# A mixer's norm weight as a per-feature column, applied by ScalarE as it takes the transposed activations

## The chip, the cores and the metric

The kernel runs on one core of a Trainium2 chip. The metric is the time of one execution on the device in microseconds, the median of several. Four engines compute side by side, each with its own order of instructions: TensorE (PE in the profile; its weight loads are PEld), VectorE (DVE), ScalarE (ACT) and GpSimd (POOL). SyncE (SP), ScalarE and GpSimd also issue DMAs, each on a queue of its own; all queues share the core's 16 DMA engines.

## The reference

A trunk of four residual layers over x of 256 tokens by 1024 features, float32:

```
for layer in range(4):
    h = rmsnorm(x, mix_norm[layer])          # y = x * rsqrt(mean(x*x) + eps) * gain
    y = (hgrn2, dilated attention, retention)[layer % 3](h)
    x = x + y
    h = rmsnorm(x, ffn_norm[layer])
    x = x + peer(h)
```

`peer` computes queries from h, picks 16 of 128 x 128 experts for each of 8 heads by two top-16 searches, and adds `sum gelu(h . u[idx]) * gate * v[idx]`. A token so reads 128 rows of `pk_u` and 128 of `pk_v`, 4 KB each, which are gathered from HBM.

`mix_norm` is [4, 1024]. It multiplies the features of h before the mixer's first product, `h @ w_in`, and nothing else uses this h.

## The kernel before

The 256 tokens are two tiles of 128. A turn is one tile of one layer, so there are eight turns (T = 0 to 7). Each turn has a foreground (norm, mixer, residual, norm, queries and top-16) and a background of 256 beats (128 u rows for dot products, 128 v rows for the weighted sum). The foreground of turn T + 1 is laid into the background of turn T: every engine's program calls `at(beat)`, which emits the background up to that beat, and `beats_of` holds the beats at which each step of the foreground stands. Turn 0's foreground runs ahead of everything, with no background beside it.

GpSimd issues the gathers, one a beat: 128 rows of 4 KB (one for each token, 512 KB in all) into one of 16 slots of `ring`. It waits first for the indices of the turn and then for the slot to be used up (`row_free`). u rows are used by VectorE (L1214), v rows by TensorE with a diagonal of weights that ScalarE makes (L600, L936), and every fourth v row by VectorE (L1220).

SyncE issues x, ident and the weight panels, 2,048 KB each, into the two slots of `wring`, in the order `W_ORDER`; a panel waits until TensorE has worked off the panel two before it. For the first panels of the kernel that is the first, second, third panel of `hg_w_in`.

A norm goes so. VectorE sums the squares of x (L1248) and scales the sum, ScalarE takes the root (`root`, L981), VectorE its reciprocal, and `norm` writes hn = x * rstd * gain in one instruction (L1252). The gain is a tile of 128 x 1024 with the same row on each partition: `gain_m` for the mixers' norm and `gain_f` for the other. TensorE transposes hn in eight blocks of 128 x 128 into two halves of `TP` (`norm_turn`, L636); ScalarE copies each half of four blocks into `hT` (`norm_features`, `to_features`, L975), where the features lie on the partitions. The mixer's first products read `hT`.

`gain_m` is loaded on ScalarE's queue: layer 0's ahead of turn 0 as the first of three loads (L1160 to L1162, with the table of masks and `gain_f`), and those of layers 1 to 3 in `queries` of the odd turns (L1124), behind the queries' keys and the next layer's table.

`TP` has two slots, and `tp_uses` lists its uses in order, turn by turn; `TP_N` gives each use its slot and number, with which both sides wait. In turn 0 the `rows` use transposes 64 constant rows, after the norm's halves: TensorE waits there for all of GpSimd's eight small constant loads.

Of the kernel before, what the change touches and what calls it, by code (L numbers as in the profile page):

```python
# [8 lines left out]
I32 = mybir.dt.int32  # L9
U32 = mybir.dt.uint32  # L10
ALU = mybir.AluOpType
ACT = mybir.ActivationFunctionType
AX = mybir.AxisListType

P = 128
D = 1024
S = 256
TILES = S // P
KT = D // P
PANEL = 512  # L20
DEPTH = 4
# [3 lines left out]
LEVELS = [64, 32, 16, 8, 4, 2, 1]  # L25
# [182 lines left out]
def tp_uses(turn):  # L208

    kind, t = turn // TILES % 3, turn % TILES  # L210
    out = [("mix", 0), ("mix", 1)]
    if turn == 0:
        out += [("rows",)]
    if kind == 0:
        out += [("y", c) for c in range(2)]
    elif kind == 1:
        out += [("qk", j) for j in range(6)]
        out += [("prob", h, b) for h in range(HEADS) for b in range(t + 1)] + [("pv",), ("y", 0)]
    else:
        out += [("y", h) for h in range(RT_HEADS)]  # L220
    out += [("ffn", 0), ("ffn", 1)]
    for j in range(PAIRS):
        out += [("keys", j), ("score_q", j)]
    return out
# [108 lines left out]
def trunk(nc, A, out):  # L333
    ctx = ExitStack()
    with ctx:
        def sb(name, shape, dt=F32):
            return ctx.enter_context(nc.sbuf_tensor(name, shape, dt))
# [4 lines left out]
        def sem(name):  # L342
            return ctx.enter_context(nc.semaphore(name))
# [1 line left out]
        x = sb("x", [P, TILES, D])  # L345
        hn = sb("hn", [P, D])
        hT = sb("hT", [P, KT, P])
        gain_m = sb("gain_m", [P, D])
        gain_f = sb("gain_f", [P, D])
        ring = sb("ring", [P, RING, D])  # L350
        wring = sb("wring", [P, 2, KT * PANEL])
# [38 lines left out]
        consts_in = sem("consts_in")  # L390
        x_in = [sem(f"x_in{t}") for t in range(TILES)]
        atgain_in = sem("atgain_in")
        gain_m_in = sem("gain_m_in")
        gain_f_in = sem("gain_f_in")
        table_in = sem("table_in")
        keys_in = sem("keys_in")
# [103 lines left out]
        @block.sync  # L500
        def _(sp):

            sp.dma_start(x[:, 0, :], A["x"][0, 0:P, :]).then_inc(x_in[0], 16)
            sp.dma_start(ident[:, :], A["c_ident"]).then_inc(ident_in, 16)
            used = {}

            def source(name):

                turn, what, rest = name[0], name[1], name[2:]
                w_i, w_o = weights(turn // TILES)  # L510
                if what == "in":
                    wide = w_i[:, 0:4096] if turn // TILES % 3 == 1 else w_i
                    return wide.rearrange("(h k p) (n c) -> n h p k c", p=P, k=4, c=D)[rest[0], rest[1]]
                if what in ("last", "narrow"):
                    return w_i.rearrange("(k p) (n c) -> n p k c", p=P, c=PANEL)[rest[0] if rest else 8]
                if what == "query":
                    return A["pk_w_q"][turn // TILES].rearrange("(k p) (n c) -> n p k c", p=P, c=PANEL)[rest[0]]
                return w_o.rearrange("(h k p) c -> h p k c", p=P, k=4)[rest[0]]

            for n, name in enumerate(W_ORDER):  # L520
                slot, _ = W_N[name]
                if n >= 2:
                    whole = released_by(W_ORDER[n - 2])
                    if whole is None:
                        sp.wait_ge(half_used, used[W_ORDER[n - 2]])
                    else:
                        ps, use = PP_N[whole]
                        sp.wait_ge(pp_full[ps], use + 1)
                if released_by(name) is None:
                    used[name] = len(used) + 1  # L530
                kt = KT if name[1] in ("last", "narrow", "query") else 4
                dst = wring[:, slot, :].rearrange("p (k c) -> p k c", k=kt)
                sp.dma_start(dst, source(name)).then_inc(w_in[slot], 16)
                if n == 1:
                    sp.dma_start(x[:, 1, :], A["x"][0, P:S, :]).then_inc(x_in[1], 16)
            for t in range(TILES):
                sp.wait_ge(x_done, TURNS - 1 + t)
                sp.dma_start(out[0, t * P:(t + 1) * P, :], x[:, t, :]).then_inc(out_done, 16)
            sp.wait_ge(out_done, 32)
# [45 lines left out]
        def _(pe):  # L585
# [318 lines left out]
                queries(T, B)  # L904

            pe.wait_ge(ident_in, 16)
            foreground(0)
            for T in range(TURNS):
                now["turn"], now["beat"] = T, 0
# [7 lines left out]
        def _(act):  # L917
# [65 lines left out]
            def norm_features(T, what, B):  # L983

                at(B[what + "_root"])
                root(0, 1)
                at(B[what + "_take"])
                for half in range(2):
                    to_features((T, what, half), hT[:, 4 * half:4 * half + 4, :])

            def hgrn(T, B):
                t = T % TILES
# [120 lines left out]
            def queries(T, B):  # L1113
                l = T // TILES
                last = T % TILES == 1
                at(B["ffn_root"])
                act.wait_ge(rest_done, due(rest_done, 2))
                act.dma_start(KEYS, A["pk_keys"][l].rearrange("h c n d -> n (h c) d")).then_inc(keys_in, 16)
                if last and l + 1 < DEPTH:
                    kind = (l + 1) % 3  # L1120
                    cols = (len(LEVELS) * P, 3 * P * 3, 1536)[kind]
                    dst = table[:, 0:cols].bitcast(I32) if kind == 0 else table[:, 0:cols]
                    act.dma_start(dst, A[("c_levels", "c_window", "c_decay")[kind]]).then_inc(table_in, 16)
                    act.dma_start(gain_m[:, :], A["mix_norm"][l + 1:l + 2].to_broadcast([P, D])).then_inc(gain_m_in, 16)  # L1124
                norm_features(T, "ffn", B)
                if T == 0:
                    hidden(0)
                if last and l + 1 < DEPTH:
                    act.dma_start(gain_f[:, :], A["ffn_norm"][l + 1:l + 2].to_broadcast([P, D])).then_inc(gain_f_in, 16)
                for j in range(PAIRS):  # L1130
                    quads = slice(4 * j, 4 * j + 4)
                    if j == PAIRS - 1:
                        at(B["gate", 0])
                        exponents(T, 0)
                    at(B["query", j] + 3)
                    to_features((T, "keys", j), KEYST[:, quads, :])
                    at(B["query_take", j])
                    ps, free = take(T, "query", j)
                    act.activation(PQ[:, quads, :].rearrange("p c s -> p (c s)"), ps, ACT.Copy).then_inc(free, 1)
                    at(B["score_take", j])  # L1140
                    if j == LATE[0] and T:
                        act.wait_ge(idx_ready, T * PAIRS)
                    to_features((T, "score_q", j), scored(j))
                if T:
                    at(B["gate", 1])
                    exponents(T, 1)

            def foreground(T):
                B = beats_of(T)
                norm_features(T, "mix", B)  # L1150
                if T == 0:
                    act.wait_ge(trig_arg, due(trig_arg))
                    act.activation(sin_t[:, :], sin_t[:, :], ACT.Sin).then_inc(trig_ready, 1)
                    act.activation(cos_t[:, :], cos_t[:, :], ACT.Sin).then_inc(trig_ready, 1)
                    act.wait_ge(lb_arg, due(lb_arg))
                    act.activation(feat[:, 0:32], feat[:, 0:32], ACT.Exp).then_inc(lb_exp, 1)
                (hgrn, attention, retention)[T // TILES % 3](T, B)
                queries(T, B)

            act.dma_start(gain_m[:, :], A["mix_norm"][0:1].to_broadcast([P, D])).then_inc(gain_m_in, 16)  # L1160
            act.dma_start(table[:, 0:len(LEVELS) * P].bitcast(I32), A["c_levels"]).then_inc(table_in, 16)
            act.dma_start(gain_f[:, :], A["ffn_norm"][0:1].to_broadcast([P, D])).then_inc(gain_f_in, 16)  # L1162
            foreground(0)
            for T in range(TURNS):
                now["turn"], now["beat"] = T, 0
# [5 lines left out]
        def _(dve):  # L1171
# [73 lines left out]
            def norm(T, gain, gain_in, beat):  # L1245

                t = T % TILES
                do(dve.tensor_tensor_reduce(hn[:, :], x[:, t, :], x[:, t, :], 1.0, 0.0, ALU.mult, ALU.add,  # L1248
                                            stat[:, 0, 0:1]))
                inverse_root(0, 1, D, beat)  # L1250
                dve.wait_ge(gain_in, 16 * (T // TILES + 1))
                dve.scalar_tensor_tensor(hn[:, :], x[:, t, :], stat[:, 2, 0:1], gain[:, :],  # L1252
                                         ALU.mult, ALU.mult).then_inc(hn_ready, 1)
# [366 lines left out]
            def foreground(T):  # L1620
# [5 lines left out]
                    dve.wait_ge(x_in[T], 16)  # L1626
                if T:
                    dve.wait_ge(hp_ready, T)
                norm(T, gain_m, gain_m_in, B["mix_hn"])
                if T == 0:  # L1630
                    setup()
                (hgrn, attention, retention)[T // TILES % 3](T, B)
# [35 lines left out]
```

## Time and profile before

| what | value |
|---|---|
| time, median of 3 runs | 3449.14 us (3448.94 to 3452.71) |
| the profiled execution's own time | 3451.63 us |
| its span, first to last instruction | 3449.8 us |
| busy share of the span | PE 78%, DVE 70%, POOL 59%, ACT 20% |
| moved by DMA | 1353.23 MB, 392 GB/s over the span |
| mean granted clock of TensorE | 0.905 |

Times in the profile are microseconds from the start of the span; "L600" is line 600 of the kernel. A row of waits or of a timeline names after the arrow what ended the idle time. DMA queue q0 is GpSimd's, q1 SyncE's and q10 ScalarE's.

### The profile page before, as it was taken

The page shows a single profiled execution, that of the slowest core. Times are in us where ns is not written, and L with a number is a line of the kernel's source. Part 1 is how long each engine was busy: PE and PEld are TensorE (multiplying, and loading weights), DVE is VectorE, ACT ScalarE, POOL GpSimd, SP SyncE. Part 2 cuts the span into 40 slices and gives each one's busy share as a digit, 9 for nine tenths or more (in the row PEclk, how much of TensorE's full clock was granted, in tenths as well). Part 3 has the DMA queues.
Part 4 walks back from the last instruction along what each step waited for, and adds up shares of the span by engine and source line. Part 5 has one row for each costly group of instructions (what it writes and reads, how often), then busy time and mean ns, then how long its engine had stood idle before and what let it go on. Part 6 is the DMA issues. An engine that isn't in the chain of part 4 may idle for free.

```text
span 3449.8 us, 29414 instructions
## 1 busy us (share of the span) xinstructions
PE 2696.5 (78%) x9449; PEld 1463.9 (42%) x9449; DVE 2411.8 (70%) x5053; ACT 699.0 (20%) x1430; POOL 2042.5 (59%) x2062
## 2 busy tenths in 40 slices
PE   6868788777887888787887888878778787894657
PEld 5553444334533345543354433544335543451222
DVE  4488855976769776684566845668867588579764
ACT  2121311222112222111112111112222122221111
POOL 0056756557565675745657456564675647667776
PEclk9889999789988999899988899998989899997899
DMA  6499999999999999999999999999999999999999
GB/s 215 174 406 409 409 399 408 409 406 409 400 403 409 403 405 401 408 409 408 402 397 409 406 404 408 392 409 406 395 398 406 409 408 401 400 379 410 373 407 378
DMA packets 387031, 1353.23 MB, mean 392 GB/s; under 512 B 35344, under 2 KB 35584, under 8 KB 386880
## 3 DMA queue, kind: packets, MB, share of 16 engines
q0 software_dynamic: 295280, 1074.26, 78.7%
q1 hardware_dynamic: 85648, 262.22, 19.6%
q10 hardware_dynamic: 5952, 14.88, 1.3%
q8 instruction: 78, 1.28, 0.2%
q14 instruction: 73, 0.60, 0.0%
HBM read 1350.17 MB, written 1.05 MB: 392 GB/s over the span
## 4 chain that ended last, share of the span: by engine, by line
DMA 46%; PE 22%; DVE 16%; POOL 10%; issue 5%; ACT 0%; DVEq 0%; SPq 0%; POOLq 0%; PEldq 0%
DMA ring<-in_pk_v,idx 34%; PE VA L600 12%; DMA ring<-in_pk_u,idx 10%; POOL ring L579 10%; DVE ring L1214 6%; PE PP L661 3%; PE PP L712 2%; PE PP L682 2%; PE PP L667 1%; DMA wring<-in_pk_w_q 1%; DVE acc L1220 1%; DMA wring<-in_hg_w_in 1%; DVE nidx L1483 1%; DVE small L1483 1%; PE PP L688 1%
## 5 line engine op out<-in xcount | busy, mean ns | idle before, releaser
L600 PE MATMUL VA<-ring,diag 128*128 128x512 f32 x3072 | 1571.7, 653 | 550.1 <-DMA ring<-in_pk_v,idx 525.3
L1214 DVE CUSTOM_DVE_ANT_0 ring<-ring,HP 128x1024 f32<-128x1024 f32 x1024 | 1230.7, 1218 | 614.5 <-DMA ring<-in_pk_u,idx 600.2
L579 POOL DMA_INDIRECT ring<-in_pk_v,idx x1024 | 1019.2, 995 | 795.3 <-PE VA L600 445.7
L579 POOL DMA_INDIRECT ring<-in_pk_u,idx x1024 | 1017.4, 994 | 599.1 <-issue 251.9
L600 PEld LDWEIGHTS VA<-ring,diag 128*128 128x128 f32 x3072 | 590.8, 204 | 1368.6 <-DMA ring<-in_pk_v,idx 728.0
L1220 DVE SCALAR_TENSOR_TENSOR acc<-ring,act_v,acc 128x1024 f32<-128x1024 f32 x256 | 328.8, 1284 | 244.4 <-DMA ring<-in_pk_v,idx 237.8
L936 ACT ACTIVATE diag<-ident,act_v 128x128 f32<-128x128 f32 x768 | 282.2, 395 | 1012.8 <-PE VA L600 838.8
L682 PE MATMUL PP<-wring,hT 128*128 128x512 f32 x704 | 326.2, 618 | 17.9 <-DMA wring<-in_at_w_in 15.3
L661 PEld LDWEIGHTS PP<-hT,wring 128*128 128x128 f32 x2048 | 239.9, 194 | 34.7 <-issue 22.2
L661 PE MATMUL PP<-hT,wring 128*128 128x128 f32 x2048 | 241.0, 277 | 7.2 <-DMA wring<-in_pk_w_q 4.1
L688 PE MATMUL PP<-hT,wring 128*128 128x128 f32 x1536 | 200.7, 298 | 49.9 <-DMA wring<-in_hg_w_in 31.9
L682 PEld LDWEIGHTS PP<-wring,hT 128*128 128x128 f32 x704 | 141.1, 201 | 203.0 <-issue 180.7
L688 PEld LDWEIGHTS PP<-hT,wring 128*128 128x128 f32 x1536 | 198.5, 214 | 58.9 <-DMA wring<-in_hg_w_in 27.5
L975 ACT ACTIVATE fg<-TP 128x512 f32<-128x512 f32 (+1 forms) x83 | 46.9, 566 | 503.4 <-PE TP L636 481.7
L712 PE MATMUL PP<-wring,fg 128*128 128x512 f32 x288 | 128.4, 600 | 1.5 <-issue 1.5
L636 PE MATMUL TP<-ident,hn 128*128 128x128 f32 x128 | 27.8, 389 | 83.2 <-DVE hn L1252 83.2
L712 PEld LDWEIGHTS PP<-wring,fg 128*128 128x128 f32 x288 | 55.4, 193 | 71.1 <-issue 71.1
L1214 DVE DVE_READ_ACCUMULATOR2_ANT act_v<- 128x1 f32 x1024 | 84.1, 82 | 0.0
L744 PE MATMUL PP<-fg 128*128 128x128 f32 x448 | 65.6, 308 | 17.8 <-DVEq L1189 17.8
L744 PEld LDWEIGHTS PP<-fg 128*128 128x128 f32 x448 | 63.1, 220 | 35.8 <-DVEq L1189 27.2
L928 ACT ACT_TABLE_LOAD x51 | 65.4, 1283 | 0.9
L636 PEld LDWEIGHTS TP<-ident,hn 128*128 128x128 f32 x128 | 23.0, 205 | 96.8 <-DVE hn L1252 82.8
(206 smaller groups left out, 1684.7 us busy)
## 6 DMA issues: line engine op xcount, KB each, us to landing
wring<-in_hg_w_in SPq DMA_DIRECT2D x32, 2048.0 KB, 14.4
wring<-in_pk_w_q SPq DMA_DIRECT2D x32, 2048.0 KB, 19.7
wring<-in_rt_w_in SPq DMA_DIRECT2D x24, 2048.0 KB, 14.1
wring<-in_at_w_in SPq DMA_DIRECT2D x18, 2048.0 KB, 15.1
wring<-in_hg_w_out SPq DMA_DIRECT2D x8, 2048.0 KB, 14.0
ring<-in_pk_u,idx POOLq DMA_INDIRECT x1024, 17.5
ring<-in_pk_v,idx POOLq DMA_INDIRECT x1024, 17.9
wring<-in_rt_w_out SPq DMA_DIRECT2D x8, 2048.0 KB, 14.3
```

The costliest lines, as they stand in the source:

```text
L579: pool.indirect_dma_start(ring[:, r, :], None, src, bass.IndirectOffsetOnAxis(ap=idx[:, turn % TILES, n:n + 1], axis=0), element_offset=tu ...
L600: last = pe.matmul(VA[:, c * PANEL:(c + 1) * PANEL], diag[:, (done - 1) % DIAGS, :], ring[:, beat % RING, c * PANEL:(c + 1) * PANEL], star ...
L661: last = pe.matmul(ps[:, o * P:(o + 1) * P], w[:, k, o * P:(o + 1) * P], hT[:, k, :], start=(k == 0), stop=(k == KT - 1))
L682: last = pe.matmul(ps, hT[:, 4 * half + k, :], w[:, k, b * PANEL:(b + 1) * PANEL], start=(half == 0 and k == 0), stop=(half == 1 and k == ...
L688: last = pe.matmul(ps[:, o * P:(o + 1) * P], w[:, k, c:c + P], hT[:, 4 * half + k, :], start=(half == 0 and k == 0 and o == 0), stop=(half ...
L712: last = pe.matmul(ps, y[:, 4 * half + k, :], w[:, k, b * PANEL:(b + 1) * PANEL], start=(half == 0 and k == 0), stop=(half == halves - 1 a ...
L744: last = pe.matmul(ps[:, j * P:(j + 1) * P], HE[n % 3][:, c:c + P], HE[n % 3][:, c:c + P], start=True, stop=True)
L928: act.activation(act_v[:, t, mine_], act_v[:, t, mine_], ACT.Gelu).then_inc(gelu_ready, 1)
L936: act.activation(diag[:, (done - 1) % DIAGS, :], ident[:, :], ACT.Copy, scale=act_v[:, t, n:n + 1]).then_inc(diag_ready, 1)
L1214: dve.tensor_tensor_reduce(ring[:, r, :], ring[:, r, :], HP[:, :], 1.0, 0.0, ALU.mult, ALU.add, act_v[:, t, n:n + 1]).then_inc(u_used, 1)
L1220: dve.scalar_tensor_tensor(acc[:, :], ring[:, r, :], act_v[:, t, n:n + 1], acc[:, :], ALU.mult, ALU.add).then_inc(vd_used, 1)
L1483: step(dve.max_index(out_i[:, c, lo], out_v[:, c, lo], src[:, c, :]))
```

## The change

- The loads of `gain_m` and the tile itself are gone.
- `mix_norm` is loaded once as 32 rows of 128 features (`mix_rows`, 16 KB) on SyncE's queue, behind x and ident and ahead of the first weight panel. TensorE transposes it as its first work, and ScalarE copies the result into `mix_gain`, 128 x 32: one column for each layer and feature block. This takes one more use of `TP` at the head of turn 0, so that the slots of turn 0's other uses change over.
- `norm` for the mixers multiplies x by rstd alone, in another form of instruction.
- ScalarE takes the mixers' hT in eight copies of 128 x 128, each with a column of `mix_gain` as scale, in place of two of 128 x 512. The other norm is as it was.
- The first loads of the mask table and of `gain_f` stand no longer at the head of ScalarE's order, but behind the take of turn 0's hT.

```diff
@@ tp_uses @@
     if turn == 0:
-        out += [("rows",)]
+        out = [("mix_rows",)] + out + [("rows",)]
@@ trunk @@
-        gain_m = sb("gain_m", [P, D])
+        mix_rows = sb("mix_rows", [DEPTH * KT, P])
+        mix_gain = sb("mix_gain", [P, DEPTH * KT])
@@ SyncE @@
             sp.dma_start(ident[:, :], A["c_ident"]).then_inc(ident_in, 16)
+            sp.dma_start(mix_rows[:, :], A["mix_norm"].rearrange("l (k p) -> (l k) p", p=P)).then_inc(mix_rows_in, 16)
@@ TensorE @@
             pe.wait_ge(ident_in, 16)
+            pe.wait_ge(mix_rows_in, 16)
+            turn_to((0, "mix_rows"), [mix_rows[:, :]])
             foreground(0)
@@ ScalarE, norm_features @@
                 for half in range(2):
-                    to_features((T, what, half), hT[:, 4 * half:4 * half + 4, :])
+                    if what == "ffn":
+                        to_features((T, what, half), hT[:, 4 * half:4 * half + 4, :])
+                        continue
+                    slot, use = TP_N[T, what, half]
+                    act.wait_ge(tp_full[slot], use + 1)
+                    for i in range(4):
+                        g = T // TILES * KT + 4 * half + i
+                        last = act.activation(hT[:, 4 * half + i, :], TP[:, slot, i * P:(i + 1) * P], ACT.Copy,
+                                              scale=mix_gain[:, g:g + 1])
+                    last.then_inc(tp_free[slot], 1)
@@ ScalarE, queries @@
-                    act.dma_start(gain_m[:, :], A["mix_norm"][l + 1:l + 2].to_broadcast([P, D])).then_inc(gain_m_in, 16)
@@ ScalarE, foreground @@
                 norm_features(T, "mix", B)
                 if T == 0:
+                    act.dma_start(table[:, 0:len(LEVELS) * P].bitcast(I32), A["c_levels"]).then_inc(table_in, 16)
+                    act.dma_start(gain_f[:, :], A["ffn_norm"][0:1].to_broadcast([P, D])).then_inc(gain_f_in, 16)
@@ ScalarE, head @@
-            act.dma_start(gain_m[:, :], A["mix_norm"][0:1].to_broadcast([P, D])).then_inc(gain_m_in, 16)
-            act.dma_start(table[:, 0:len(LEVELS) * P].bitcast(I32), A["c_levels"]).then_inc(table_in, 16)
-            act.dma_start(gain_f[:, :], A["ffn_norm"][0:1].to_broadcast([P, D])).then_inc(gain_f_in, 16)
+            slot, use = TP_N[0, "mix_rows"]
+            act.wait_ge(tp_full[slot], use + 1)
+            act.activation(mix_gain[:, :], TP[:, slot, 0:DEPTH * KT], ACT.Copy).then_inc(tp_free[slot], 1)
+            act.wait_ge(tp_free[slot], use + 1)
@@ VectorE, norm @@
+                if gain is None:
+                    dve.tensor_scalar(hn[:, :], x[:, t, :], stat[:, 2, 0:1], None, ALU.mult).then_inc(hn_ready, 1)
+                    return
@@ VectorE, foreground @@
-                norm(T, gain_m, gain_m_in, B["mix_hn"])
+                norm(T, None, None, B["mix_hn"])
```

## Rows read from the trace of the kernel before

**Rows 1.** the page, its 40 slices: DMA share in tenths, GB/s

```profile
DMA  6499999999999999999999999999999999999999
GB/s 215 174 406 409 409 399 408 409 406 409 400 403 409 403 405 401 408 409 408 402 397 409 406 404 408 392 409 406 395 398 406 409 408 401 400 379 410 373 407 378
```

**Rows 2.** table by stages, 200 to 500 us; DMA share, GB/s last

```profile
200.00:500.00 300.00, 233.09 (x877) 130.86 (x876) 240.17 (x475) 71.93 (x133) 187.21 (x186) 0.91 1.03 407
```

**Rows 3.** GpSimd's waits: us in total, times, longest

```profile
POOL ring L579 <- PE VA L600: 450.5, 239, 7.6
...
POOL ring L579 <- DVE idx L1534: 163.7, 1, 163.7
```

**Rows 4.** the page's DMA issues: count, KB each, median us to landing

```profile
ring<-in_pk_v,idx POOLq DMA_INDIRECT x1024, 17.9
```

**Rows 5.** the chain that ended last, first 60 us: start, duration

```profile
1.66 18.31 DMA wring<-in_hg_w_in
...
20.11 8.74 PE PP L688 x64
...
28.86 7.66 DMA wring<-in_hg_w_in
...
36.56 14.57 PE PP L688 x128
```

**Rows 6.** timeline, first 60 us: start, duration, engine, line

```profile
10.65 0.60 ACT L975 ACTIVATE hT<-TP 128x512 f32<-128x512 f32 x1 [2.79 <-PE TP L636]
11.50 0.60 ACT L975 ACTIVATE hT<-TP 128x512 f32<-128x512 f32 x1 [0.26 <-PE TP L636]
...
14.06 0.37 PE L636 MATMUL TP<-ident,rows 64*128 64x64 f32 x1 [2.60 <-DMA fg<-in_c_inv_at]
...
25.47 0.17 DVE L1617 TENSOR_SCALAR lb<-lb 128x8 f32<-128x8 f32 x1
...
32.44 0.60 ACT L1009 ACTIVATE fg<-PP 128x512 f32<-128x512 f32 x1 [7.83 <-PE PP L688]
...
57.98 0.74 DVE L1350 COPY_PREDICATED fg<-table,PP 128x512 f32<-128x512 int32 x1 [0.23 <-PE PP L744]
```

**Rows 7.** the page's DMA queues: packets, MB, share

```profile
q10 hardware_dynamic: 5952, 14.88, 1.3%
```

**Rows 8.** DMA queues in 0:10 (three rows), 0:16, 10:16, 16:20 us

```profile
DMA packets 987, 2.77 MB, mean 277 GB/s; under 512 B 130, under 2 KB 322, under 8 KB 987
...
q1 hardware_dynamic: 456, 1.28, 37.8%
q10 hardware_dynamic: 374, 1.33, 36.8%
...
q1 hardware_dynamic: 759, 2.51, 49.3%
...
DMA packets 565, 1.63 MB, mean 271 GB/s; under 512 B 141, under 2 KB 187, under 8 KB 565
...
q1 hardware_dynamic: 407, 1.61, 98.6%
```

**Rows 9.** the weight ring's first two loads, first 20 us

```profile
L533 SPq DMA_DIRECT2D wring<-in_hg_w_in x2: 426/757/1088, 1.7 to 2.1; - x2
...
DMA to landing us min/median/max: 18.3/20.6/22.9
```

**Rows 10.** groups by form, VectorE's and ScalarE's: busy us, mean ns

```profile
L1252 DVE SCALAR_TENSOR_TENSOR hn<-x,stat,gain_m 128x1024 f32<-128x1024 f32 x8 | 10.3, 1285 | 0.3
...
L1290 DVE TENSOR_SCALAR fg<-fg 128x1024 f32<-128x1024 f32 x4 | 2.8, 694 | 0.1
...
L936 ACT ACTIVATE diag<-ident,act_v 128x128 f32<-128x128 f32 x768 | 282.2, 395 | 1012.8 <-PE VA L600 838.8 <-DVE act_v L1200 173.5
```

**Rows 11.** timeline of two later stretches, 604:616 and 1030:1046

```profile
608.65 1.97 PE L636 MATMUL TP<-ident,hn 128*128 128x128 f32 x8 [7.52 <-DVE hn L1252]
...
1037.12 3.61 ACT L936 ACTIVATE diag<-ident,act_v 128x128 f32<-128x128 f32 x12 [1.64 <-DVE act_v L1200]
```

More of the change, by code:

```diff
@@ L392, in trunk @@
         atgain_in = sem("atgain_in")
-        gain_m_in = sem("gain_m_in")
+        mix_rows_in = sem("mix_rows_in")
         gain_f_in = sem("gain_f_in")
```

## The prediction, made before the change was run

> **What bounds the kernel now.** I read the forty slices of the page first [rows 1]. The DMA row stands at 9 in all but the first slice and the rate near 400 GB/s from the third slice on: the reader is to see that two stretches with different limits follow each other, a short one without expert gathers and a long one in which the DMA engines never rest. The table by stages says the same with a number: 407 GB/s at a DMA share of 1.03 [rows 2]. GpSimd's waits show where the border is and who waits behind it [rows 3]: 163.7 us once for the first indices, then 450.5 us in 239 waits for TensorE to free a ring row. A v gather lands 17.9 us after its issue [rows 4], and at 407 GB/s a gather of 512 KB takes 1.29 us, so 14 of the ring's sixteen rows are on order at a time. In the long part then a row freed a microsecond late makes the order queue shorter, not the DMA engines idle. There, bytes set the time.
>
> The short part is read from the chain of work that ended last, over the first 60 us [rows 5]. It is one serial path: the first weight panel is on the way for 18.3 us, TensorE works on it for 8.74 us, the slot is then free and the third panel (7.66 us) sets when TensorE goes on at 36.56. Nothing of this path is beside other work of the kernel: what is gained here moves the end. The timeline of the start [rows 6] shows the rest of it ahead of the first panel: hT is complete at 12.10 (11.50 + 0.60), the constants' transpose stands at 14.06, and TensorE then sits until 20.11 for the panel.
>
> **The long part: bytes.** The change drops four gain_m loads of 512 KB. Three of them are issued inside the long part (one a layer, beside the next layer's table). 524,288 B / 407 GB/s is 1.29 us each, 3.9 us for three. The ceiling is the share of their queue: 1.3% of 3449.8 us for 14.88 MB [rows 7] is 3.0 us a MB, so 4.7 us for 1.57 MB; the floor is 0, if the engines' time goes to rows that nobody waits for yet. I take 3.9.
>
> The Trainium skill prices such loads otherwise: "DMA: Bandwidth & Descriptors", section "Anatomy of one DMA", fits one DMA as 2.0 us plus its bytes over 436 GB/s, 3.2 us each; by it three are 9.6 us and the sum would be 5.7 us lower. How much of a load's time on the way is spent beside others no row here separates.
>
> **The start: who shares with the first panel.** ScalarE's queue issues gain_m, the mask table and gain_f (512, 448 and 512 KB by their shapes) at once, while SyncE's queue issues x, ident and two 2,048 KB panels. By 10 us SyncE's queue had moved 1.28 MB and ScalarE's 1.33 MB [rows 8]. For the first panel SyncE's queue must move 0.52 + 0.07 + 2.10 = 2.69 MB: it had 2.51 at 16 us and runs at 1.61 MB in the next 4 us, so on average the bytes are there at 16.4 us and the landing is at 19.97 (1.66 + 18.31): the slowest of the 16 engines is 3.5 us behind.
>
> After the change ScalarE's queue is empty until hT is taken. Early bound: SyncE's queue gets those slots, 2.77 - 0.16 = 2.61 MB by 10 us (0.16 is GpSimd's part, 2.77 less the two others), the last 0.10 MB in another 0.3 us, plus 3.5 us of lag, plus 0.4 us for the mix_rows issue now ahead of it (the two panels' issues are that far apart [rows 9]): 14.2. Late bound: only ScalarE's bytes go, 1.51 MB at the 403 GB/s of 16 to 20 us is 3.7 us, less 0.4: 16.7. Between 10 and 16 us all queues moved just 1.63 MB (271 GB/s) with no cause that I can name, and some of that may remain; so I take 15.0, nearer the early bound, since most of the bytes needed were moved by 10 us.
>
> Is anything else late then? hn needs no gain now. mix_rows is 16 KB in 32 pieces behind ident, under 1 us behind it; its transpose is 0.4 us like that of the constants [rows 6], its copy of 32 columns no longer than that, and a table load of 1.28 us may follow before the root, at most 2.1 us in all. The gain multiply shrinks by 0.5 us (below), the takes grow by 1.0. From 12.10 hT gets to 12.6 to 14.7, or earlier as x lands earlier too. The constants' transpose at 14.06 waits for GpSimd's small loads, which also lose a competitor. Both are under 15.0. VectorE's setup ends at 25.6 [rows 6], while the first sigmoid goes from 32.4 to about 27.3: still covered.
>
> Then the second panel. It landed at 25.0 (issued at 2.1, 22.9 on the way) [rows 9]. Of ScalarE's 1.51 MB ahead of it, gain_m is gone and the moved two loads (0.98 MB, issued near 13.5) still share with it: 0.52 MB less at 407 GB/s, 23.7. TensorE is done with the first at 15.0 + 8.74 = 23.7 and with the second 7.3 us later (14.57 for two panels), 31.0; the third is issued at 23.7 and lands at 31.4, where it was 36.5. **The start gives 5.1 us.** With 16.7 it gives 3.4; with 14.2 still about 5.1, held by the second panel and the third's 7.7 us. Nothing is the floor, if the dip between 10 and 16 us sets the landing whatever the queues hold. The mask table is first read at 58 us [rows 6], gain_f by the norm after the whole mixer; moved behind the takes both land near 20 and cost nothing. Their two issues stand ahead of the sine in ScalarE's order; what they may hold there lies in the 6.8 us between setup's end and the first sigmoid.
>
> **The engines.** VectorE: eight multiplies by rstd and gain at 1,285 ns become multiplies by rstd alone, nearest row 694 ns for a one-source form with constants [rows 10]; with a column operand I take 0.75 (bounds 0.69 and 1.28), 0.5 us less each. ScalarE: two takes of 0.60 us become eight copies with a column scale; twelve such copies (from another memory) take 3.61 us [rows 11], 0.29 a step after the first of 395 ns [rows 10]. Eight in a row are 7 x 0.29 + 0.40 = 2.4 us against 1.45 now (10.65 to 12.10), 1.0 more; without overlap 8 x 0.395 = 3.2, 1.7 more; their own floor is the present 1.45. Net, hT is 0.5 us later per mixer (0 to 1.7). Behind the wait for hT in TensorE's order stand the first panel of the mixer and later expert products; it already waited 7.52 us for hn in the shown turn [rows 11] with gathers running on. So I charge nothing for seven turns; with that cover gone it is 7 x 0.5 = 3.5 us, at most 7 x 1.7 = 12.
>
> **Sum.** 3449.8 - 5.1 - 3.9 = 3440.8 of span. The profiled execution took 3451.63, 1.8 around its span, and lies 2.5 above the median of the runs, 3449.14. So 3449.14 - 9.0 = **3440.1 us**.
>
> **The rivals.** A, the start only: the freed bytes buy no time, since a turn's end is set by the order on TensorE and GpSimd; 3449.1 - 5.1 = 3444.0. For it: GpSimd's waits for TensorE; against: share 1.03. B, bytes only: the first panel lands no earlier because of the dip, or hT, constants or mix_rows take its place at 20; 3445.2. C, neither shows: 3449. D, slower: each hold of TensorE for the longer take isn't absorbed but handed on by late ring rows to GpSimd, who has little to catch up with. A hold of up to 1.7 plus one lost gather of 1.29 us is up to 3.0 a turn, 21 us over seven turns, less the 9: up to 3461; 3457 at 2.4 a turn. It decides once a hold costs over (9.0 + 6.9) / 7 = 2.3 us; against it stands the full order queue. E, the freed loads save more than their bytes: a 2,048 KB panel on an idle queue is on the way for 7.66 us [rows 5], 2.5 more than its 5.15 at 407 GB/s; were those 2.5 saved with each of three loads, the time would be 3449.1 - 5.1 - 11.4 = 3432.6. Against it, fourteen gathers on order cover each other's fixed parts. The Trainium skill's fit of one DMA, quoted above, points the way of E.
>
> **How the numbers follow.** Forecast 0.50 (its own range 3437 to 3443), A 0.17, B 0.12, C 0.10, D 0.08, E 0.03. About 0.2%, 6.9 us, is what a measurement here can tell from no change, so the border is 3442.2. The forecast case falls just beyond it for most of its range (0.50, less 0.02 for its upper edge, plus E and 0.05 of A, which lies 1.8 from the border, within the runs' own scatter of 3.8): faster 0.56, same 0.36, slower 0.08. The range 3435 to 3450 takes in A, B, C and the ceilings (4.7 for the bytes, 5.9 at the start, 20.1 - 14.2, where the second panel comes earlier too), and leaves out D and E, 0.11, and some scatter.
>
> **What would show it.** In the changed trace: first wide matmul at 14 to 17 us and not 20.1, third panel landed near 31.4, GpSimd's one wait for indices near 158.6 and not 163.7; eight copies a mixer of 0.4 us at steps near 0.3; VectorE's multiply near 0.75; gain_m gone from the issues and the total at 1351.1 MB or so; the long part at the same 407 GB/s and share. Wrong it would be if the first panel still lands near 20, if mix_rows lands late and holds TensorE's first transpose, if the stretch from the first gather to the end isn't some 4 us shorter, or if gaps in the DMA row appear where mixers begin.

## The result, and the profile after

The changed kernel takes 3355.51 us (median of 6 runs, 3354.73 to 3356.49) against 3451.62 for the kernel before beside it: a ratio of 0.9723, with a 95% interval of 0.9711 to 0.9736, 96 us less. The forecast was 9 us less, and its range ended 80 us above the measurement. Nearly all of the gain lies in the long part, for which the forecast had 3.9 us.

The page of the changed kernel, its slices, its queues and an issue row, as in [rows 1, 4, 7]:

```profile
DMA  6499999999999999999999999999999999999999
GB/s 217 177 406 420 419 417 419 420 417 419 416 420 415 402 419 417 419 420 420 418 415 420 418 420 417 414 417 420 394 404 418 419 420 403 410 403 420 390 419 375
...
q10 hardware_dynamic: 5376, 12.78, 1.0%
...
ring<-in_pk_v,idx POOLq DMA_INDIRECT x1024, 16.5
```

and its table by stages, as in [rows 2], with the DMA share and the rate last:

```profile
200.00:500.00 300.00, 240.93 (x937) 136.89 (x936) 248.44 (x508) 72.94 (x137) 191.16 (x191) 0.94 1.03 419
```

The rate has gone from 407 to 419 GB/s at an unchanged DMA share of 1.03, and stands higher in nearly every slice from the fourth on. The DMA engines are as busy as before and move 3% more. The bytes fell by 2.08 MB, as forecast (1353.23 to 1351.15). By an estimate from these rates, a long part of some 3,280 us (3449.8 less the start) at 419 and not 407 GB/s is 94 us shorter: nearly all of the result. A gather takes 16.5 us from issue to landing where it took 17.9, and GpSimd's waits for TensorE, as in [rows 3], fell from 450.5 to 354.2 us:

```profile
POOL ring L581 <- PE VA L602: 354.2, 200, 6.9
...
POOL ring L581 <- DVE idx L1552: 160.9, 1, 160.9
```

The short part is seen in the chain over the first 60 us, as in [rows 5]:

```profile
2.12 15.32 DMA wring<-in_hg_w_in
...
17.57 8.88 PE PP L690 x64
...
26.47 7.38 DMA wring<-in_hg_w_in
...
33.90 14.57 PE PP L690 x128
```

And in the timeline of the same stretch, as in [rows 6]:

```profile
11.24 0.66 ACT L1000 ACTIVATE hT<-TP,mix_gain 128x128 f32<-128x128 f32 x2
...
13.23 0.36 PE L638 MATMUL TP<-ident,rows 64*128 64x64 f32 x1 [2.69 <-DMA fg<-in_c_inv_at]
...
24.63 0.17 DVE L1635 TENSOR_SCALAR lb<-lb 128x8 f32<-128x8 f32 x1
...
30.05 0.60 ACT L1022 ACTIVATE fg<-PP 128x512 f32<-128x512 f32 x1 [6.26 <-PE PP L690]
```

hT is complete at 11.90 (11.24 + 0.66), the constants' transpose stands at 13.23, the first panel lands at 17.44, and TensorE reaches the third at 33.90, 2.7 us earlier. The first gather's indices come 2.8 us earlier (160.9 for 163.7). The queues over the first 10 and from 10 to 16 us, as in [rows 8]:

```profile
DMA packets 879, 2.23 MB, mean 223 GB/s; under 512 B 141, under 2 KB 365, under 8 KB 879
...
q1 hardware_dynamic: 690, 2.06, 62.6%
...
DMA packets 547, 1.67 MB, mean 278 GB/s; under 512 B 111, under 2 KB 157, under 8 KB 547
```

SyncE's queue, now without ScalarE's beside it, moved 2.06 MB by 10 us (1.28 before), not the 2.61 that the early bound gave it: it didn't take over all of the freed slots. The engines' own groups, as in [rows 10]:

```profile
L1267 DVE TENSOR_SCALAR hn<-x,stat 128x1024 f32<-128x1024 f32 x8 | 6.0, 754 | 0.3
...
L1000 ACT ACTIVATE hT<-TP,mix_gain 128x128 f32<-128x128 f32 x64 | 17.4, 383 | 36.7 <-PE TP L638 36.7
```

The eight takes of a later mixer on the timeline, as in [rows 11]:

```profile
592.92 2.18 ACT L1000 ACTIVATE hT<-TP,mix_gain 128x128 f32<-128x128 f32 x8 [4.12 <-PE TP L638]
```

The multiply is 754 ns, the eight takes last 2.18 us from the first to the last, 0.73 more than the 1.45 of before in turn 0, and less the 0.53 that VectorE saves hT is 0.2 us later: within the forecast's 0 to 1.7.

So the question of this study is not what the new instructions cost, but why every DMA of the kernel has become faster.

### The profile page after: what moved, and what is told of

Its sections match the earlier page's. It is cut to its first block, busy times and chain, and to the rows that moved or that the text cites. A ratio compares the mean times of both kernels' runs of the same rounds, so it can differ in the third digit from the quotient of the medians.

```text
span 3354.5 us, 29456 instructions
## 1 busy us (share of the span) xinstructions
PE 2674.2 (80%) x9450; PEld 1457.3 (43%) x9450; DVE 2403.3 (72%) x5053; ACT 707.7 (21%) x1480; POOL 2034.8 (61%) x2062
## 2 busy tenths in 40 slices
DMA packets 386503, 1351.15 MB, mean 403 GB/s; under 512 B 35296, under 2 KB 35568, under 8 KB 386352
## 3 DMA queue, kind: packets, MB, share of 16 engines
q0 software_dynamic: 295280, 1074.26, 78.9%
q8 instruction: 78, 1.28, 0.1%
## 4 chain that ended last, share of the span: by engine, by line
DMA 40%; PE 25%; DVE 17%; POOL 11%; issue 6%; ACT 0%; SPq 0%; DVEq 0%; PEldq 0%; POOLq 0%; ACTq 0%
DMA ring<-in_pk_v,idx 27%; PE VA L602 14%; DMA ring<-in_pk_u,idx 12%; POOL ring L581 11%; DVE ring L1229 7%; PE PP L663 4%; PE PP L714 3%; PE PP L684 1%; DVE acc L1235 1%; PE PP L669 1%; PE PP L690 1%; DVE nidx L1501 1%; DMA wring<-in_hg_w_in 1%; DVE small L1501 1%; PE PP L746 1%
## 5 line engine op out<-in xcount | busy, mean ns | idle before, releaser
L602 PE MATMUL VA<-ring,diag 128*128 128x512 f32 x3072 | 1554.1, 648 | 484.2 <-DMA ring<-in_pk_v,idx 470.0
L581 POOL DMA_INDIRECT ring<-in_pk_u,idx x1024 | 1006.7, 983 | 596.6 <-issue 254.3
L746 PE MATMUL PP<-fg 128*128 128x128 f32 x448 | 61.3, 295 | 20.4 <-DVEq L1204 20.4
L932 ACT ACTIVATE act_v<-act_v 128x16 f32<-128x16 f32 x64 | 13.8, 215 | 250.9 <-DVE act_v L1229 250.4
## 6 DMA issues: line engine op xcount, KB each, us to landing
ring<-in_pk_v,idx POOLq DMA_INDIRECT x1024, 16.5
```

Of the source, the lines that this page charges most:

```text
L581: pool.indirect_dma_start(ring[:, r, :], None, src, bass.IndirectOffsetOnAxis(ap=idx[:, turn % TILES, n:n + 1], axis=0), element_offset=tu ...
L602: last = pe.matmul(VA[:, c * PANEL:(c + 1) * PANEL], diag[:, (done - 1) % DIAGS, :], ring[:, beat % RING, c * PANEL:(c + 1) * PANEL], star ...
L746: last = pe.matmul(ps[:, j * P:(j + 1) * P], HE[n % 3][:, c:c + P], HE[n % 3][:, c:c + P], start=True, stop=True)
L932: act.activation(act_v[:, t, mine_], act_v[:, t, mine_], ACT.Gelu).then_inc(gelu_ready, 1)
```

## The experiments

**What the diff does beside its words.** gain_m was a tile of 4,096 bytes a partition; mix_rows and mix_gain in its place take 512 + 128. All that is allocated behind them, gain_f, the ring, the weight ring, the table, the foreground's tile, lies 3,456 bytes lower. The ring began at byte 41,088 of a partition, 128 past a multiple of 256; now it begins at 37,632, which is 147 x 256. Theory 1: the place of the rows in the on-chip memory sets the rate. Theory 2: the change's own loads or instructions do. Four kernels tell them apart; each adds one unused tile, for example

```diff
+        sb("gap", [P, 32])
         gain_f = sb("gain_f", [P, D])
```

with 32 columns of 4 bytes for the strip of 128 bytes, and 48, 64 or 864 for the others.

> The changed kernel with an unused strip of 3,456 bytes a partition ahead of gain_f, so that gain_f, the ring, the weight ring and all that follow lie again exactly where they lay before. Theory 1 (places): the unforeseen gain comes from the ring and the weight ring starting at a multiple of 256 bytes after the change (37,632 for the ring) and 128 bytes past one before it (41,088); with the old places the gather rate falls back from 419 to 407 GB/s and the time to 3442 us (3439 to 3447), which is what the change itself is worth. Theory 2 (the change): fewer loads on ScalarE's queue or a faster norm raised the rate everywhere; then the strip does nothing: 3355 us and 419 GB/s.

> The kernel before with an unused strip of 128 bytes a partition ahead of gain_f and no other edit. Theory 1 (places): the ring is at 41,216, a multiple of 256, the rate rises to 419 GB/s and the time falls by the 96 us less the forecast 9, to about 3364 us (3358 to 3370). Theory 2 (the change): 3451 us and 407 GB/s.

> The kernel before with an unused strip of 256 bytes a partition ahead of gain_f. Theory 1 in its form with multiples of 256: the ring is at 41,344, again 128 past one, so nothing changes: 3451 us. A rival form (the old place was bad in itself, any shift helps; or what counts is 512): the time falls here too, towards 3365.

> The kernel before with an unused strip of 192 bytes a partition ahead of gain_f: the ring is 64 bytes past a multiple of 256. If a row that starts off the boundary costs one piece more whatever the distance: as before, 3451 us. If the cost goes with the distance from the boundary below (64 bytes in place of 128): half the gain, about 3408 us. If a multiple of 64 were enough, the kernel before would have been fast already, so 3365 us would throw out the boundary theory.

Measured beside 3451.08 us of the kernel before:

| kernel | ring past a multiple of 256 | time, us | ratio, 95% interval |
|---|---|---|---|
| changed, old places | 128 | 3444.30 | 0.9982 (0.9972 to 0.9991) |
| before, 128 bytes | 0 | 3362.99 | 0.9745 (0.9729 to 0.9761) |
| before, 256 bytes | 128 | 3451.79 | 1.0004 (0.9994 to 1.0013) |
| before, 192 bytes | 64 | 3453.91 | 1.0007 (0.9997 to 1.0017) |

The stage from 200 to 500 us, first of the changed kernel at the old places, then of the kernel before with 128 bytes (last column):

```profile
200.00:500.00 300.00, 232.00 (x892) 129.85 (x891) 240.53 (x482) 71.36 (x133) 191.59 (x187) 0.94 1.03 407
```

```profile
200.00:500.00 300.00, 238.72 (x929) 136.00 (x928) 247.05 (x500) 72.24 (x136) 189.17 (x191) 0.94 1.03 419
```

Theory 2 is out: with the old places the whole change is left and the rate is 407 again. An unused strip of 128 bytes gives the kernel before 88 us (82 to 94), and with the 6.8 us (3.1 to 9.7) that the change gives at the old places that is 95 of the 96. A shift by 256 gives nothing, so it isn't the old place as such, and 64 past the boundary is no better than 128. These four can't tell 256 from 512: in both fast kernels, this one and the changed one, the ring begins 256 past a multiple of 512, and after the shift by 256 it is off both boundaries. The last version below settles it.

**The DMA engines by themselves.** Is it the rows' place alone, or does it need the other engines' reads beside it, or a mixture of queues? One kernel has none of the decoder's work; its core, abridged, is

```python
DIRECT = (0, 128, 64, 32, 192, 0)      # bytes past a multiple of 256
GATHER = (0, 128, 0, 128)
...
for n in range(60):
    eng.wait_ge(land[n % 12], ...)     # the load before in this tile has landed
    o = off // 4 + n % 12 * D
    issue(n, buf[:, o:o + D])          # 512 KB: 128 rows of 4 KB
```

> Loads alone, none of the decoder's work: six stretches of 60 plain loads of 512 KB (SyncE's queue, twelve tiles in turn) whose rows in the on-chip memory start 0, 128, 64, 32, 192 and again 0 bytes past a multiple of 256, then four stretches of 60 gathers like the kernel's (GpSimd's queue) with 0, 128, 0 and 128, the last two beside VectorE multiplying at full load. If a row off the boundary costs the DMA engines a piece more by itself: about 420 GB/s in the stretches with 0, about 407 in each of the others, with and without VectorE. If it takes other engines' reads beside the writes: no difference until the last two stretches. If it takes a mixture of queues: no difference at all.

It was run once. Its table by stages, one row inside each of the ten stretches in the order of the two lists, DMA share and GB/s last:

```profile
core 0: us, DVE busy (x) POOL busy (x), PEclk, DMA share, GB/s
20.00:60.00 40.00, 0.00 (x0) 0.00 (x0) 1.00 1.03 420
100.00:140.00 40.00, 0.00 (x0) 0.00 (x0) 1.00 1.03 410
180.00:220.00 40.00, 0.00 (x0) 0.00 (x0) 1.00 1.03 410
255.00:295.00 40.00, 0.00 (x0) 0.00 (x0) 1.00 1.03 409
330.00:370.00 40.00, 0.00 (x0) 0.00 (x0) 1.00 1.03 411
410.00:450.00 40.00, 0.00 (x0) 0.00 (x0) 1.00 1.03 420
490.00:540.00 50.00, 0.00 (x0) 37.80 (x41) 1.00 1.02 418
575.00:625.00 50.00, 0.00 (x0) 37.78 (x41) 1.00 1.03 410
655.00:705.00 50.00, 48.62 (x41) 37.81 (x41) 1.00 1.03 420
740.00:790.00 50.00, 48.62 (x41) 38.11 (x40) 1.00 1.03 410
```

Both stretches on the boundary run at 420 GB/s, the four off it at 409 to 411, whether 32, 64, 128 or 192 bytes past. The gathers do the same (418 and 410), and VectorE at 97% busy (48.62 of 50 us) changes neither (420 and 410). So neither another engine nor another queue is needed: when the DMA engines are full, loads whose 4 KB rows begin off a multiple of 256 bytes take 2.4% longer (420 / 410), the gathers 2.0 and 2.4%. The DMA share reads 1.03 in both, so a share can't show it; the rate does.

The Trainium skill has this in "DMA: Bandwidth & Descriptors", section "How a descriptor splits into AXI transactions": a transaction carries at most 256 bytes and must start at a 256-byte boundary, so a run of bytes that starts between two boundaries begins with a transaction from the boundary below it, whose first bytes are of no use and still take beats of 32 bytes. An estimate by that count gives a 4,096-byte row 130 beats in place of 128 at 64 bytes past and 132 at 128, 1.6 and 3.1% more. The page tells this of reads; here it was the place written to that lay off the boundary. The rows above agree on the boundary but not on the size: they show 2.4% at either, and no growth with the distance. So where the cost arises inside the DMA engines is not shown; that the place causes it is.

**Which tiles carry it.** Four strips on the kernel before, in ones and twos, move single tiles onto the boundary:

```diff
         # ring alone: a strip here ...
+        sb("gap", [P, 32])
         gain_f = sb("gain_f", [P, D])
         ring = sb("ring", [P, RING, D])
         # ... and a second here; weight ring and rest: only this one
+        sb("gap2", [P, 32])
         wring = sb("wring", [P, 2, KT * PANEL])
         # weight ring alone: gap2 and one more here; rest alone: only this one
+        sb("gap3", [P, 32])
         table = sb("table", [P, 1536])
```

> The kernel before with 128 bytes ahead of gain_f and 128 more ahead of the weight ring: gain_f and the ring start at a multiple of 256, the weight ring, the table and all behind them 128 past one. If each byte counts alike wherever it goes, the gathers' 1,074 of 1,353 MB carry 0.79 of the 88 us that the first strip alone gave: 3381 us. If only bytes in the order queue of GpSimd matter: 3363.

> The kernel before with 128 bytes ahead of the weight ring alone: the ring stays 128 past a multiple of 256, the weight ring and all behind it start at one. By the share of bytes (262 and 15 MB of 1,353, and the keys' pieces of 512 bytes, where one piece more weighs most): 0.21 of 88 us, 3433 us; if only the gathers' rows matter, 3451.

> The kernel before with 128 bytes ahead of the weight ring and 128 more ahead of the table: the weight ring alone is moved to a multiple of 256. The strip ahead of the weight ring alone gave 38 us for 0.21 of the bytes. If the 262 MB of weights carry that: 3413 us. If it was the tiles behind it (the queries' keys in pieces of 512 bytes, the tables, the index tile that GpSimd reads): 3446 to 3451 us.

> The kernel before with 128 bytes ahead of the table alone: ring and weight ring as before, the table, the foreground's tile with the keys, and the index tile moved to a multiple of 256. If the keys' short pieces or the index tile carry the 38 us: near 3413 to 3430 us, with the keys' share of the DMA engines falling from 1.3 to 1.1%. If the weights do: the keys' own 0.2% of 3450, 7 us, so 3444 us.

The first two beside 3451.07 us of the kernel before, the last two beside 3451.32:

| on the boundary | time, us | ratio, 95% interval | less than before, us |
|---|---|---|---|
| ring | 3372.24 | 0.9774 (0.9759 to 0.9789) | 79 |
| weight ring and all behind it | 3413.05 | 0.9887 (0.9871 to 0.9902) | 38 |
| weight ring | 3419.35 | 0.9904 (0.9887 to 0.9920) | 32 |
| table and all behind it | 3443.10 | 0.9975 (0.9966 to 0.9985) | 8 |

Their stages from 200 to 500 us, in the table's order, with the rate last; they are four kernels, so four fences:

```profile
200.00:500.00 300.00, 242.11 (x920) 137.84 (x920) 246.19 (x500) 72.94 (x137) 192.55 (x192) 0.91 1.03 417
```

```profile
200.00:500.00 300.00, 236.04 (x894) 134.13 (x894) 242.47 (x490) 72.11 (x133) 186.65 (x188) 0.93 1.03 412
```

```profile
200.00:500.00 300.00, 235.87 (x898) 134.42 (x897) 243.43 (x491) 71.91 (x133) 186.37 (x187) 0.93 1.03 411
```

```profile
200.00:500.00 300.00, 233.45 (x882) 131.89 (x881) 240.59 (x478) 71.86 (x132) 187.48 (x186) 0.91 1.03 408
```

Every group of tiles carries some. The table and all behind it gave 8 us (5 to 12) for 15 MB, far more than their share of the bytes. ScalarE's queue loads them, and its share of the engines' time on that kernel's page fell from 1.3 to 1.1% (0.2% of 3450 is 7 us):

```profile
q10 hardware_dynamic: 5952, 14.88, 1.1%
```

The queries' keys, in pieces of 512 bytes, are 8.4 of these 15 MB. In the traces the 4,096 packets of 2 KB that carry them took 107 ns in the mean before and 84 here, while a gather's packet of 4 KB goes only from 164.5 to 160.2 when its ring is moved with all the rest.

Weight ring (32) and rest (8) add up to the 38 of both. But ring (79) and the rest (38) make 117, where all together gave 88: my expectations by bytes, 3381 and 3433, were both too high. The rates say the same: 10 and 5 GB/s more, where all together gave 12. Seen from the kernel with all of these on the boundary (3362.99), only the weight ring and the rest off it, 0.2 of the bytes, costs 9 us, only the ring off it, 0.8 of the bytes, costs 50, and all off it 88. So a load off the boundary costs less when others beside it lie on it. The queues' shares show where: with the ring alone moved, SyncE's weights take 19.6% of 3,369 us, 660 us, where they took 676 before, and 659 when they are moved too; with the weight ring and the rest moved and the ring not, the gathers take 78.9% of 3,411 us, 23 less than the 78.7% of 3,450 before (a tenth of a per cent is 3 us). The two rows in this order:

```profile
q1 hardware_dynamic: 85648, 262.22, 19.6%
```

```profile
q0 software_dynamic: 295280, 1074.26, 78.9%
```

A queue so becomes faster by what is done to the rows of its neighbours. What they share that does this is not settled.

**The forecast's two terms, at the old places.** One kernel moves only the two loads; one leaves out only the three later loads of gain_m, with VectorE's waits for them, and so multiplies layers 1 to 3 by layer 0's row:

```diff
 # late loads, ScalarE's foreground
                 norm_features(T, "mix", B)
                 if T == 0:
+                    act.dma_start(table[:, 0:len(LEVELS) * P].bitcast(I32), A["c_levels"]).then_inc(table_in, 16)
+                    act.dma_start(gain_f[:, :], A["ffn_norm"][0:1].to_broadcast([P, D])).then_inc(gain_f_in, 16)
 # late loads, ScalarE's head
-            act.dma_start(table[:, 0:len(LEVELS) * P].bitcast(I32), A["c_levels"]).then_inc(table_in, 16)
-            act.dma_start(gain_f[:, :], A["ffn_norm"][0:1].to_broadcast([P, D])).then_inc(gain_f_in, 16)
 # no later gains, ScalarE's queries
-                    act.dma_start(gain_m[:, :], A["mix_norm"][l + 1:l + 2].to_broadcast([P, D])).then_inc(gain_m_in, 16)
 # no later gains, VectorE's norm
-                dve.wait_ge(gain_in, 16 * (T // TILES + 1))
+                dve.wait_ge(gain_in, 16 if gain is gain_m else 16 * (T // TILES + 1))
```

> The kernel before, places as before, with only the loads of the mask table and of gain_f moved behind the take of turn 0's hT; gain_m is still loaded at the head. It tests the start's term. Forecast for the whole start was 5.1 us, of which the two moved loads are 0.98 of 1.51 MB: 3448 us, first wide matmul near 17. In the changed kernel that matmul came at 17.57, 2.5 us earlier, so if the moved loads carry it, some 2 us: 3449. If the dip between 10 and 16 us sets it: 3451.

> The kernel before, places as before, without the three later loads of gain_m (layers 1 to 3 are multiplied by layer 0's row, so that part of the computation is changed). It tests the bytes' term. By bytes: 3.9 us less, 3447.2. If a load saves its fixed part too: 11 us less, 3440. If freed bytes buy nothing: 3451.

Beside 3451.07 us, the late loads took 3447.03 (0.9989, 0.9980 to 0.9998), 4.0 us less (0.7 to 6.9), and the kernel without the later gains 3446.82 (0.9988, 0.9979 to 0.9998), 4.3 us less (0.7 to 7.2). The chain of the one with late loads, first 60 us:

```profile
1.66 13.13 DMA wring<-in_hg_w_in
...
24.48 7.68 DMA wring<-in_hg_w_in
```

and that of the changed kernel at the old places:

```profile
2.12 13.19 DMA wring<-in_hg_w_in
...
24.37 7.93 DMA wring<-in_hg_w_in
```

There the first panel landed at 14.8 and 15.3 (forecast 15.0), the third at 32.2 and 32.3 (forecast 31.4, before 36.5). But one execution's start is a weak measure. In the traces of the nine kernels here whose start is as before, the third panel landed anywhere from 35.3 to 38.0 us, in the four with the loads moved from 32.2 to 33.9; the medians are 3.7 us apart. gain_m still stands at the head in the kernel with late loads, and its first panel, at 14.8, lies among the 14.5 to 17.4 of the other three: as far as single traces tell, what the start gives comes from the two moved loads. Both terms lie near the forecast, each with an interval that leaves out zero by only 0.7 us, and together, 8.3, they are within the 6.8 us (3.1 to 9.7) that the change is worth without the shift.

**A version beyond both.** x begins at byte 16,512, 128 past a multiple, in both kernels. With a strip of 128 bytes ahead of x and one ahead of gain_f every tile that DMAs fill in bulk is on the boundary.

```diff
+        sb("gap", [P, 32])
         x = sb("x", [P, TILES, D])
...
+        sb("gap2", [P, 32])
         gain_f = sb("gain_f", [P, D])
```

> The changed kernel with 128 bytes ahead of x and 128 ahead of gain_f: every tile that a DMA writes in bulk starts at a multiple of 256, x as well, which was 128 past one in both kernels. x is 1 MB of 1,351: by bytes 0.1 us, in the first load 0.04 us. 3355 us, no difference that shows.

It took 3356.42 us (0.9720, 0.9704 to 0.9736), the same as the changed kernel. Nothing more is to be had from x. It also answers the question left above: its ring begins at 37,888, a multiple of 512, where the changed kernel's is 256 past one, and both are equally fast. So a multiple of 256 is what counts.

## Why the prediction was wrong

- **What bounds the kernel** was right: a serial start and a long part in which the DMA engines never rest. It is the reason that a 3% change of their rate came through nearly in full.
- **The long part: bytes** failed at one step, the division by 407 GB/s taken as the same before and after ("the long part at the same 407 GB/s and share"). The 3.9 us for the bytes themselves agree with the 4.3 measured (0.7 to 7.2). But the rate depends here on where the rows lie too, 407 off and 419 GB/s on the boundary. The diff deletes a tile ahead of the ring, and I priced the tile's loads and not its place. What the runs put there: 88 us for 128 bytes of shift.
- **The start**: forecast 5.1; moving the two loads alone gave 4.0 (0.7 to 6.9), and the third panel came 3.7 earlier between the medians of the traces, 2.7 in the changed kernel's own. The path (first panel, second, third) was the right one. The early bound's step, SyncE's queue getting all of ScalarE's slots by 10 us, was wrong (2.06 MB, not 2.61). The 15.0 that I took between the bounds met the landing at 15.3 in one execution and missed it at 17.4 in another, where the first wide matmul, at 17.57, was outside the 14 to 17 forecast: I had read the landing at 19.97 of one execution as if it were fixed, while it lies between 18.2 and 20.4 in the nine traces with that start. Nothing else became late: hT was ready at 11.9 and the constants at 13.2.
- **The engines**: multiply 0.75 forecast, 0.754 measured; takes 2.4 forecast, 2.18 measured; nothing was charged for them, and no cost of theirs showed in the 6.8 us at the old places.
- **The sum** of what I had considered, 9.0, stands against 6.8 (3.1 to 9.7) with the places held: it holds for what it counted, and that is a tenth of the whole.
- **The rivals**: A and B each lack one of the two terms; the runs speak for both terms, but by little (each interval begins at 0.7 us), and the 6.8 us alone would fit A or B as well. C is out, since 6.8 has a lower end of 3.1. D, the slower one, didn't come: at the old places the change is faster, and the dips of the rate in the slices stand mostly where they stood before. E (a fixed part of 2.5 us a load, 11.4 us for three) is out by the run without the later gains, whose 4.3 us end at 7.2. So are the 9.6 us of the fit of the Trainium skill that the prediction quotes ("DMA: Bandwidth & Descriptors", section "Anatomy of one DMA"); the page gives it for DMAs that GpSimd issues, and these three are ScalarE's, in a stretch where the engines never rest. None of the rivals had the rate itself as what moves, and the range rested on these alone: I read the rate, and didn't ask what sets it.

## What to carry to other kernels

When a kernel is bound by DMA, work out the address of every tile that loads fill, modulo 256, before and after an edit: adding or deleting any tile ahead of them moves them all, and here a strip of 128 unused bytes was worth 88 us, over ten times what the edit itself gave. Between two profiles compare the rate in GB/s first, since the DMA share read 1.03 at either rate and hides it. And when a measured gain is far over the sum of its terms, put the old addresses back under the new code before explaining anything by the code.

## What the runs showed of the hardware

- With the DMA engines full, 4 KB rows on a 256-byte boundary of the on-chip memory load at 418 to 420 GB/s and off it at 409 to 411, plain loads and gathers alike, with VectorE busy or idle; for plain loads the distance from the boundary (32, 64, 128 or 192 bytes) makes no difference.
- In the whole kernel it is 419 against 407 GB/s and 2.6% of the time. Rows of 512 bytes lose more: packets of 2 KB of the keys took 84 ns on the boundary and 107 off it.
- The cost depends on the neighbours: with 0.2 of the bytes off the boundary the kernel loses 9 us, with 0.8 of them 50, with all 88.
- At the start SyncE's queue, with only 0.17 MB of GpSimd's beside it, moved 2.06 MB in 10 us, where before it and ScalarE's had moved 2.61 together: it didn't fill the engines there, while later one queue does (410 to 420 GB/s in the kernel of loads alone). Why is open.
- Eight ScalarE copies of 128 x 128 from the matmul accumulator with a column scale take 383 ns each and 2.18 us in a row.
